# Two units of the second layer's weights are loaded into the first layer's transposed rows, and the own rows are copied later

## The chip, the cores and the metric

The kernel runs on the 8 NeuronCores of one Trainium2 chip. It is written engine by engine, with semaphores set by hand. The metric is the time on the device in microseconds (us) of the slowest core. Each core computes the whole first layer for all 512 tokens, and of the second layer only its own 64 tokens (every eighth one), so the cores don't exchange anything.

## The reference, cut to what matters

The model has two layers on a residual stream x of 512 tokens x 1024. The first is gated linear attention, the second dilated windowed attention in three groups of 16 heads, whose keys and values come from one projection of the normed stream behind the first layer:

```
x = x + gla_mixer(rmsnorm(x, a_norm), ...)            # 4 heads; q, k, v, z, low-rank gate; output projection
kv = rmsnorm(x, kv_norm) @ w_kv                       # keys and values of three groups, 1024 x 12288
h = rmsnorm(x, b_norm);  proj = h @ b_w_in            # queries of three groups and the gate z, 1024 x 8192
for (window, dilation) in ((128, 1), (512, 4), (2048, 16)):
    s = q k / sqrt(128) - slope * distance;  p = softmax(s);  o = p v;  lse
o = sum over groups of softmax(lse) * o;  o = o * silu(z)
x = x + o @ b_w_out;  return rmsnorm(x, final_norm)
```

All weights are float32 and are read once by each core.

## The kernel before, in words

**First layer.** The weights come in units of 1 MB (512 KB for q and k) through two slots of `wstore`. ScalarE rounds a unit into a high part, VectorE subtracts to get the low part, and TensorE makes each product in three passes (high-high, high-low, low-high). The other factor is the transposed stream, `hT` (a high and a low part, 2 MB each; 128 partitions x 8 x 512). The last of the four heads (`head(..., last=True)`) has seven units: two of v, two of the gate z, then three of the output projection. Its eighth product tile (`LAST["ends"][3]` is 8) is the last gate product, and the last that reads `hT` in this layer; the three output projections behind it read other memory.

**Second layer.** `w_second` has 44 units of 2 MB that each core loads in the order `LOADS`, from one queue (SP), into places that are reused. Places 0 to 2 are thirds of `arena`, 3 to 5 of `wstore`, 6 and 7 lie in `arena_f`, 8 is `big`, 9 and 10 (`H_HI`, `H_LO`) are the two halves of `hT`. `USED` is the order in which TensorE reads the units: four of q0 (U_Q0), four of q1, then the absorbed-key units (U_WK) between those of q2, then k2, k1, z, v1, v2, v0 and the output projection (U_OUT). A unit is written here as Q0+0, Q0+1 and so on. `EARLY` gives the places of the first eight units of `USED`; behind those, each unit takes the place that was taken longest ago (`places()`). Three late units have places of their own: V0+3 in `big`, OUT+0 and OUT+1 in `hT`. For a place that has been used, `load_big(u)` waits until the unit that was there before has been read (for a unit that is the first half of a pair, until the first half of its product is done, `pair_read`); for a place used for the first time, a wait stands in the loop over `LOADS[4:]` on line 570.

Before, Q0+0, Q0+1, Q0+2 go to `arena` and Q0+3 to place 6 within the last head; then Q1+0, Q1+1, Q1+2 to `wstore` as its slots come free, and Q1+3 to place 7. The ninth unit, WK+0, takes place 0 again when the first half of the product `q0p0` (that of Q0+0 and Q0+1) is done. Ahead of WK+0 in SP's queue stand eight copies of 32 KB (line 586), the core's own rows of the stream, out of `cls_rows` into `x_own`. ScalarE waits for them before it writes `stage` (the same memory as `cls_rows`) for the first time, at the product k1u0, and VectorE waits for them at the very end.

Between the layers ScalarE and VectorE write the transposed, normed stream into `hT` again, for the scores of the first group. TensorE makes the products `q0p0` and `q0p1` from the own rows; within `q0p0` (`roots_by_token`, behind its sixth step) it makes the product that spreads the roots over the tokens and the first 16 transposes (line 1535, four to each of the four AT banks), within `q0p1` (`rows_and_queries`, behind its second step) the second 16. ScalarE's `transposed` takes the high part out of a bank, VectorE's `transposed_lo` (line 993) the low part, and that frees the bank. ScalarE's copies wait for the root product to be copied out, which is behind the first half of `q0p0`; so `hT`'s high half is written after Q0+0's steps.

Of the kernel before, what the change touches and what calls it, by code (L numbers as in the profile page):

```python
# [76 lines left out]
def adds(pj, at, tiles_of_units, **more):  # L77

    ends = [sum(tiles_of_units[:k + 1]) for k in range(len(tiles_of_units))]
    return dict(more, ends=ends, unit=len(ends), halves=2 * len(ends), pj_slots=len(pj), at_slots=len(at),  # L80
                pj_full=len(pj) - pj.count(None), pj_fd=pj.count("D"),
                at_full=len(at) - at.count(None), at_fa=at.count("A"), at_fd=at.count("D"))
# [9 lines left out]
LAST = adds(PJ_LAST, AT_HEAD, [1, 3, 1, 3, 8, 8, 8], **PER_HEAD)  # L92
# [58 lines left out]
PLACES = 11  # L151
BIG, H_HI, H_LO = 8, 9, 10
LATE = {U_V0 + 3: BIG, U_OUT: H_HI, U_OUT + 1: H_LO}
EARLY = {0: 0, 1: 1, 2: 2, 3: 6, 4: 3, 5: 4, 6: 5, 7: 7}
LOADS = [USED[n] for n in EARLY] + USED[len(EARLY):]


def places():

    place = {USED[n]: p for n, p in EARLY.items()}  # L160
    free = [EARLY[n] for n in range(len(EARLY)) if EARLY[n] not in (6, 7)]
    for u in USED[len(EARLY):]:
        if u == U_V1 + 3:
            free.remove(5)
        if u in LATE:
            place[u] = LATE[u]
            continue
        place[u] = free.pop(0)
        free.append(place[u])
    return place  # L170


PLACE = places()
OWN_ROWS_AHEAD_OF = next(u for u in LOADS[4:] if any(PLACE[w] == PLACE[u] for w in LOADS[:LOADS.index(u)]))


def units_before(u):

    return [w for w in LOADS[:LOADS.index(u)] if PLACE[w] == PLACE[u]]
# [12 lines left out]
class Uses:  # L192
# [17 lines left out]
    def freed(self, name):  # L210
# [4 lines left out]
G_USES = Uses(("roots", "D"), ("q0p0", "D"), ("q0p1", "D"), ("q1p0", "D"), ("q1p1", "D"),  # L215
              *[(f"ab{h}", "D") for h in range(HH)], ("q2p0", "D"), *[(f"ab{h}", "D") for h in range(HH, HEADS)],
              ("q2p1", "D"), ("k2p0", "D"), ("k2p1", "D"), *[(f"k1u{u}", "A") for u in range(4)],
              ("zp0", "D"), ("zp1", "D"), *[(f"v1u{u}", "A") for u in V1_ORDER], ("v2p0", "A"), ("v2p1", "A"),
              ("op0", "D"), ("op1", "D"), ("out", "D"), ("out_right", "D"))
T_USES = Uses(("s00", "A"), ("s01", "D"), ("s02", "A"), ("s03", "D"), ("k1t0", "D"), ("k1t1", "D"), ("k1t2", "D"), ("s1a", "A"), ("s2", "A"),  # L220
              ("k1t3", "D"), ("s1b", "D"),
              *[(f"grp{g}", "D") for g in range(8)], *[(f"pt{g}", "D") for g in range(8)],
              *[(f"ph{b}{k}", "AD"[k % 2]) for b in range(NB) for k in range(4)], ("ot0", "D"), ("ot1", "D"), ("fin", "D"))
# [66 lines left out]
def trunk(nc, x, front_in, w_gate_up, gate_bias_in, w_qk, w_first, w_second, final_norm, masks, core_consts, out):  # L290
    ctx = ExitStack()
    with ctx:
# [139 lines left out]
        pj_full, pj_fd = sem("pj_full"), sem("pj_fd")  # L432
# [15 lines left out]
        g_full, g_fa, g_fd = sem("g_full"), sem("g_fa"), sem("g_fd")  # L448
        t_full, t_fa, t_fd = sem("t_full"), sem("t_fa"), sem("t_fd")
# [75 lines left out]
        @block.sync  # L525
        def _(sp):
            def load(c, k, unit):
                u = c("unit", k)
                slot = c.parity("unit", k, 2)
                if u >= 2:  # L530
                    sp.wait_ge(lo_done, c("halves", 2 * k - 2))
                sp.dma_start(raw[slot][:, 0:unit[1] * unit[2]], unit[0]).then_inc(raw_full[slot], 16)

            def load_big(u):
                if units_before(u):
                    w = units_before(u)[-1]
                    if first_of_pair(w):
                        sp.wait_ge(pair_read, PAIR_PRODUCTS.index(LAST_READER[w]) + 1)
                    else:
                        sp.wait_ge(g_full, G_USES.nth(LAST_READER[w]))  # L540
                sp.dma_start(ring[PLACE[u]], w_second[u]).then_inc(w_in[PLACE[u]], 16)

            sp.dma_start(front[:, :], front_in).then_inc(front_landed, 16)
            for b in range(NB):
                sp.dma_start(x1[:, b, :], x[b * P:(b + 1) * P, :]).then_inc(x_in[b], 16)
            c = Span(B_PRO, PRO)
            load(c, 0, FIRST_QK[0])
            sp.dma_start(wup[0:UP_ROWS, :], w_gate_up).then_inc(wup_in, 16)
            sp.dma_start(gate_bias, gate_bias_in.to_broadcast([P, 512])).then_inc(wup_in, 16)
            load(c, 1, FIRST_QK[1])  # L550
            sp.dma_start(cst[:, :], masks).then_inc(m_in, 16)

            def head(h, c, last=False):
                units = head_units(h, last)
                for k, unit in enumerate(units):
                    if last and k == len(units) - 1:
                        sp.wait_ge(ats, c("ats", 1))
                        sp.wait_ge(at_fd, c("at_fd", NL + 3))
                        for u in LOADS[:3]:
                            load_big(u)  # L560
                        sp.wait_ge(at_full, c("at_full", NL + 7))
                        load_big(LOADS[3])
                    load(c, k, unit)
                if h == 0:
                    sp.dma_start(own_cst[:, :], core_consts).then_inc(m_in, 16)

            turns(head)
            c = Span(B_LAST, LAST)
            head(GH - 1, c, True)
            for u in LOADS[4:]:  # L570
                if not units_before(u):
                    if PLACE[u] == BIG:
                        sp.wait_ge(t_full, T_USES.nth("pt7"))
                    elif PLACE[u] in (H_HI, H_LO):
                        sp.wait_ge(t_full, T_USES.nth("ph33"))
                    elif PLACE[u] == 3:
                        sp.wait_ge(lo_done, c("halves", LAST["halves"]))
                    else:
                        last_of = {4 + c.parity("unit", k, 2): k for k in (5, 6)}
                        sp.wait_ge(pj_full, c("pj_full", LAST["ends"][last_of.get(PLACE[u], 6)]))  # L580
                if u == OWN_ROWS_AHEAD_OF:
                    sp.wait_ge(at_fa, B_MID["at_fa"] + 1)
                    sp.wait_ge(at_fd, B_MID["at_fd"] + 1)
                    for half in range(2):
                        for b in range(NB):
                            sp.dma_start(x_own[OWN * half + QB * b:OWN * half + QB * (b + 1), :],
                                         cls_rows[2 * QB * b:2 * QB * b + QB, 512 * half:512 * (half + 1)]).then_inc(x_own_in, 16)
                load_big(u)
            sp.wait_ge(g_full, G_USES.nth("zp1"))
            for half in range(2):  # L590
                sp.dma_start(fnorm[half * OWN:(half + 1) * OWN, :], final_norm[512 * half:512 * (half + 1)].rearrange(
                    "(a n) -> a n", a=1).to_broadcast([OWN, 512])).then_inc(fn_in, 16)
            sp.wait_ge(y_done, 1)
            for half in range(2):
                sp.dma_start(out[:, 512 * half:512 * (half + 1)], x_own[half * OWN:(half + 1) * OWN, :]).then_inc(out_done, 16)
            sp.wait_ge(out_done, 32)
# [349 lines left out]
        def _(dve):  # L946
# [42 lines left out]
            def transposed_lo(c, p, done, first=0):  # L989
                for k in range(4):  # L990
                    dve.wait_ge(ht_hi, done + 4 * p + k + 1)
                    w = (slice(None), slice(2 * k, 2 * k + 2), slice(256 * p, 256 * p + 256))
                    nc.vector.tensor_tensor(hT[1][w], AT[c.parity("at_slots", first + 4 * p + k, 4)][:, :].rearrange(
                        "p (c t) -> p c t", c=2), hT[0].bitcast(FP)[w], ALU.subtract).then_inc(at_fd, 1)

            nc.vector.memset(tick, 0.0).then_inc(pj_fd, 4)
            c = Span(B_PRO, PRO)
# [229 lines left out]
            c = Span(B_MID, MID)  # L1227
# [19 lines left out]
            dve.wait_ge(g_full, G_USES.nth("roots"))  # L1247
            o = PJ[G_USES.at("roots") % 4]
            nc.vector.tensor_copy(r_row[:, :], o[:, 0:P]).then_inc(g_fd, 1)
            transposed_lo(c, 0, KC, 4)  # L1250

            def turned(name, dst, p):
# [138 lines left out]
            for g in range(8):  # L1391
# [6 lines left out]
                w = (slice(None), slice(max(2 * b - 1, 0), 2 * b + 1), slice(P * half, P * (half + 1)))  # L1398
# [32 lines left out]
            for e, name in enumerate(("out", "out_right")):  # L1431
                dve.wait_ge(g_full, G_USES.nth(name))
                w = slice(256 * e, 256 * (e + 1))
# [6 lines left out]
            s, v_, r, n = AT[T_USES.at("fin") % 4][:, 0:1], var[:, 0:1], rstd[:, 0:1], nwt[:, 0:1]  # L1440
# [593 lines left out]
```

## Time and profile before

| | us |
|---|---|
| median of 3 runs (range) | 666.61 (665.62 to 753.06) |
| the profiled execution | 663.49 |
| its span on the slowest core (core 0) | 661.6 |
| spans of the eight cores | 655.9 to 661.6 |
| busy: TensorE, VectorE, ScalarE, GpSimd | 641.2, 377.7, 245.2, 72.9 |
| bytes loaded by a core | 127.29 MB |

The first layer ends at about 402 us. The span is that of one core from its first to its last instruction; the time of the execution has about 2 us around it. Times given with a row are us from the start of the core's span. `PJ` and `AT` are the two sets of four PSUM banks.

### The profile page before, as it was taken

The page shows a single profiled execution, that of the slowest core. Times are in us where ns is not written, and L with a number is a line of the kernel's source. Part 1 is how long each engine was busy: PE and PEld are TensorE (multiplying, and loading weights), DVE is VectorE, ACT ScalarE, POOL GpSimd, SP SyncE. Part 2 cuts the span into 40 slices and gives each one's busy share as a digit, 9 for nine tenths or more (in the row PEclk, how much of TensorE's full clock was granted, in tenths as well). Part 3 has the DMA queues.
Part 4 walks back from the last instruction along what each step waited for, and adds up shares of the span by engine and source line. Part 5 has one row for each costly group of instructions (what it writes and reads, how often), then busy time and mean ns, then how long its engine had stood idle before and what let it go on. Part 6 is the DMA issues. An engine that isn't in the chain of part 4 may idle for free.

```text
span 661.6 us, 10838 instructions; the slowest of 8 cores (655.9 to 661.6 us)
## 1 busy us (share of the span) xinstructions
PE 641.2 (97%) x4500; PEld 500.6 (76%) x4500; DVE 377.7 (57%) x839; ACT 245.2 (37%) x454; POOL 72.9 (11%) x80
## 2 busy tenths in 40 slices
PE   4999999999999999999999999999998999999996
PEld 4778888888888888888888876668675855559784
DVE  4886567668276866478654766362716647823111
ACT  5666254235262442453424415120314533623000
POOL 0033000150000430003300001051600000000000
PEclk9999999999999999999999999999997999999998
DMA  7412015210133121041329666999999999999780
GB/s 220 170 64 96 33 64 208 95 69 33 33 127 128 63 97 33 18 174 65 124 97 306 236 254 209 333 340 346 342 338 345 343 346 340 339 333 357 262 301 17
DMA packets 12833, 127.29 MB, mean 192 GB/s; under 512 B 1552, under 2 KB 1680, under 8 KB 4080
## 3 DMA queue, kind: packets, MB, share of 16 engines
q1 hardware_dynamic: 12784, 126.59, 56.3%
q8 instruction: 36, 0.59, 0.3%
q14 instruction: 13, 0.11, 0.0%
HBM read 126.06 MB, written 0.26 MB: 191 GB/s over the span
## 4 chain that ended last, share of the span: by engine, by line
PE 81%; DMA 9%; DVE 6%; POOL 2%; ACT 1%; issue 1%; SPq 0%; DVEq 0%
PE PJ L1478 49%; PE AT L1478 9%; DMA arena<-in_w_second 8%; PE PJ L1727 5%; PE AT L1599 3%; PE PJ L1710 2%; PE PJ L1942 2%; PE PJ L1930 2%; POOL x L631 2%; PE PJ L1792 1%; DMA x<-in_x 1%; PE PJ L1739 1%; PE AT L1620 1%; DVE arena_w L1309 1%; DVE big L1354 1%; PE AT L1576 1%
## 5 line engine op out<-in xcount | busy, mean ns | idle before, releaser
L1478 PE MATMUL PJ<-wstore_r,hT_hi 128*128 128x512 f32 x512 | 159.8, 393 | 0.0
L1478 PEld LDWEIGHTS PJ<-wstore_r,hT_hi 128*128 128x128 f32 x512 | 94.6, 188 | 19.0
L646 ACT ACTIVATE wstore_r<-wstore,front 128x128 fp32r<-128x128 f32 (+2 forms) x144 | 78.0, 619 | 65.9 <-PE PJ L1478 65.9
L1478 PE MATMUL PJ<-wstore_r,hT_lo 128*128 128x512 f32 x256 | 99.9, 390 | 0.0
L1478 PE MATMUL PJ<-wstore_r,arena_r 128*128 128x512 f32 x400 | 96.6, 395 | 0.0
L961 DVE SCALAR_TENSOR_TENSOR wstore_r<-wstore,front,wstore_r 128x128 fp32r<-128x128 f32 (+2 forms) x144 | 86.5, 661 | 12.8 <-ACT wstore_r L646 12.7
L1478 PEld LDWEIGHTS PJ<-wstore_r,arena_r 128*128 128x128 f32 x400 | 75.1, 188 | 17.7 <-DVE x L1074 0.2
L612 POOL TENSOR_TENSOR arena<-arena 128x256 f32<-128x256 f32 x28 | 26.6, 951 | 275.9 <-ACT arena L739 229.8
L1074 DVE TENSOR_TENSOR x<-PJ,x 128x512 f32<-128x512 f32 x64 | 42.8, 687 | 23.7 <-PE PJ L1478 23.5
L1478 PEld LDWEIGHTS PJ<-wstore_r,hT_lo 128*128 128x128 f32 x256 | 48.0, 188 | 10.3
L1478 PE MATMUL PJ<-hT_hi,wstore_r 128*128 128x512 f32 x128 | 41.0, 392 | 0.0
L1108 DVE TENSOR_TENSOR arena<-arena 128x256 f32<-128x256 f32 x56 | 23.1, 456 | 10.7 <-PE AT L1599 8.5
L1478 PE MATMUL AT<-arena_r 128*128 128x512 f32 x120 | 27.9, 389 | 0.0
L1478 PEld LDWEIGHTS PJ<-hT_hi,wstore_r 128*128 128x128 f32 x128 | 24.0, 188 | 5.0
L827 ACT ACTIVATE arena_r<-x 128x512 fp32r<-128x512 f32 x16 | 10.1, 632 | 46.9 <-POOL x L631 46.9
L734 ACT ACTIVATE arena<-arena 128x512 f32<-128x512 f32 x28 | 17.6, 627 | 26.6 <-POOL arena L613 26.6
L1599 PEld LDWEIGHTS AT<-arena 128*64 128x64 f32 (+6 forms) x224 | 24.4, 176 | 2.8 <-issue 1.4
L1478 PEld LDWEIGHTS AT<-arena_r 128*128 128x128 f32 x120 | 22.5, 188 | 4.7
L1128 DVE COPY_PREDICATED arena<-cst,AT 64x64 f32<-64x64 int32 (+6 forms) x112 | 18.1, 246 | 13.8 <-issue 13.5
L631 POOL TENSOR_TENSOR x<-x,front 128x512 f32<-128x512 f32 x16 | 21.5, 1376 | 38.9 <-DVE x L1275 38.9
L970 DVE TENSOR_SCALAR small<-small 128x4 f32<-128x4 f32 x6 | 1.0, 169 | 43.3 <-ACT scr L769 42.9
L1478 PE MATMUL PJ<-hT_lo,wstore_r 128*128 128x512 f32 x64 | 24.9, 389 | 0.0
(249 smaller groups left out, 1024.9 us busy)
## 6 DMA issues: line engine op xcount, KB each, us to landing
arena<-in_w_second SPq DMA_DIRECT2D x21, 2048.0 KB, 20.9
wstore<-in_w_second SPq DMA_DIRECT2D x18, 2048.0 KB, 22.2
wstore<-in_w_first SPq DMA_DIRECT2D x24, 1024.0 KB, 4.8
wstore<-in_w_qk SPq DMA_DIRECT2D x8, 512.0 KB, 3.5
arena_f<-in_w_second SPq DMA_DIRECT2D x2, 2048.0 KB, 18.7
hT_store<-in_w_second SPq DMA_DIRECT2D x2, 2048.0 KB, 13.1
x<-in_x SPq DMA_DIRECT2D x4, 512.0 KB, 7.6
big<-in_w_second SPq DMA_DIRECT2D x1, 2048.0 KB, 21.3
```

Of the source, the lines that this page charges most:

```text
L612: pool.tensor_tensor(d[:, :, 0, :], ref, v[:, :, 0, :], ALU.subtract)
L631: pool.tensor_tensor(absorbed_raw(h), absorbed_raw(h), gain[:, G_KV:G_KV + KC].unsqueeze(2).to_broadcast([P, KC, OWN]), ALU.mult).then_inc ...
L646: ins = nc.scalar.activation(dst[:, j, :], src[:, j, :], ACT.Copy, scale=gain[:, unit[3] + j:unit[3] + j + 1])
L734: nc.scalar.activation(ee[:, i % 2, :], ee[:, i % 2, :], ACT.Exp).then_inc(lve, 1)
L961: ins = nc.vector.scalar_tensor_tensor(out=dst[:, j, :], in0=src[:, j, :], scalar=gain[:, unit[3] + j:unit[3] + j + 1], in1=h[:, j, :], op ...
L1074: nc.vector.tensor_tensor(o, PJ[(tile + t) % 4][:, :], o, ALU.add).then_inc(pj_fd, 1)
L1108: ins = nc.vector.tensor_tensor(d, s, e, ALU.mult)
L1128: ins = nc.vector.copy_predicated(atd[s, b, :].rearrange("p (n u l) -> p n u l", u=2, l=L)[:, :, 1, :], m[s].rearrange("p (n u l) -> p n u ...
L1478: ins = nc.tensor.matmul(out_ap, stat_[a], mov[b], start=start and i == 0, stop=stop and i == 2)
L1599: ins = nc.tensor.matmul(o[s, b * 64:b * 64 + 64].rearrange("p (n l) -> p n l", l=LEVELS[i]), d[:, s], q, start=True, stop=True)
L1710: ins = nc.tensor.matmul(o[half_rows(half), :], lhs[:, k, 0:OWN], w[:, k % KHALF, 512 * half:512 * (half + 1)], start=k == 0, stop=k == KC ...
L1727: ins = nc.tensor.matmul(o[QUAD * q:QUAD * (q + 1), 256 * s:256 * (s + 1)], lhs[:, k, QUAD * s:QUAD * (s + 1)], w[:, k % KHALF, cols], sta ...
```

## The change

The first eight places become ten. Q0+0 and Q0+1 go into the two halves of `hT` (places 9 and 10); SP issues them behind the last first-layer load, once the eighth product tile of the last head is done. The four units that are loaded ahead of that load are now Q0+2, Q0+3, Q1+0 and Q1+1; `wstore` takes Q1+2, WK+0 and WK+1. From Q2+2 on the order of loads is the old one, most of them in another place. `OWN_ROWS_AHEAD_OF` was the first unit that reuses a place (WK+0) and is now the third one (WK+2), so the own rows are copied behind Q2+0 and Q2+1, and SP then waits for the first half of `q1p0`. VectorE waits for the end of `q0p0` (which now reads Q0+1 out of `hT`'s low half) before it writes the low parts there.

```diff
-EARLY = {0: 0, 1: 1, 2: 2, 3: 6, 4: 3, 5: 4, 6: 5, 7: 7}
+EARLY = {2: 0, 3: 1, 4: 2, 5: 6, 0: H_HI, 1: H_LO, 6: 3, 8: 4, 9: 5, 7: 7}
 LOADS = [USED[n] for n in EARLY] + USED[len(EARLY):]
...
-    free = [EARLY[n] for n in range(len(EARLY)) if EARLY[n] not in (6, 7)]
+    free = [EARLY[n] for n in range(len(EARLY)) if EARLY[n] < 6]
...
-OWN_ROWS_AHEAD_OF = next(u for u in LOADS[4:] if any(PLACE[w] == PLACE[u] for w in LOADS[:LOADS.index(u)]))
+OWN_ROWS_AHEAD_OF = [u for u in LOADS[4:] if any(PLACE[w] == PLACE[u] for w in LOADS[:LOADS.index(u)])][2]
...
             for u in LOADS[4:]:
-                if not units_before(u):
-                    if PLACE[u] == BIG:
-                        sp.wait_ge(t_full, T_USES.nth("pt7"))
-                    elif PLACE[u] in (H_HI, H_LO):
-                        sp.wait_ge(t_full, T_USES.nth("ph33"))
+                if u in LATE:
+                    sp.wait_ge(t_full, T_USES.nth("pt7" if PLACE[u] == BIG else "ph33"))
+                elif not units_before(u):
+                    if PLACE[u] in (H_HI, H_LO):
+                        sp.wait_ge(pj_full, c("pj_full", LAST["ends"][3]))
                     elif PLACE[u] == 3:
                         sp.wait_ge(lo_done, c("halves", LAST["halves"]))
...
             nc.vector.tensor_copy(r_row[:, :], o[:, 0:P]).then_inc(g_fd, 1)
+            dve.wait_ge(g_full, G_USES.nth("q0p0"))
             transposed_lo(c, 0, KC, 4)
```

## Rows read from the trace of the kernel before

**Rows 1.** The page, busy us (share of the span) and instructions of each engine.
```profile
PE 641.2 (97%) x4500; PEld 500.6 (76%) x4500; DVE 377.7 (57%) x839; ACT 245.2 (37%) x454; POOL 72.9 (11%) x80
```

**Rows 2.** TensorE's waits: who waited for whom, us in total, times, longest.
```profile
PE PJ L1478 <- DVE arena_w L1309: 3.2, 1, 3.2
...
PE PJ L1478 <- DVE wstore_r L1309: 0.8, 1, 0.8
```

**Rows 3.** The chain that ended last, 461 to 575: start, us, what.
```profile
472.29 27.75 DMA arena<-in_w_second
...
504.44 13.96 PE PJ L1478 x48
...
518.83 5.52 PE PJ L1478 x24
...
524.37 23.94 DMA arena<-in_w_second
```

**Rows 4.** Windows: length, engines' busy time, granted clock, DMA share, GB/s.
```profile
374.00:382.00 8.00, 8.00 (x36) 6.48 (x35) 6.30 (x9) 3.16 (x4) 0.00 (x0) 1.00 0.07 31
...
425.00:500.00 75.00, 74.80 (x1152) 53.53 (x1146) 29.86 (x43) 12.36 (x19) 21.48 (x16) 1.00 1.00 341
...
503.40:510.25 6.85, 5.81 (x14) 4.58 (x15) 6.32 (x6) 4.08 (x3) 0.00 (x0) 0.50 1.00 336
```

**Rows 5.** SP's issues in order of time: start, us, line, count.
```profile
360.77 0.33 SPq L532 DMA_DIRECT2D wstore<-in_w_first  x1
382.29 18.06 SPq L541 DMA_DIRECT2D wstore<-in_w_second  x3
...
402.67 5.28 SPq L586 DMA_DIRECT2D x_own<-arena_f  x8
408.00 11.41 SPq L541 DMA_DIRECT2D arena<-in_w_second  x3
...
419.08 0.33 SPq L541 DMA_DIRECT2D arena<-in_w_second  x1
```

**Rows 6.** Issue to landing, us, of those at 360.77, 382.29, 400.02, 408.00, 419.08.
```profile
wstore<-in_w_first SPq DMA_DIRECT2D x1, 1024.0 KB, 15.2
...
wstore<-in_w_second SPq DMA_DIRECT2D x1, 2048.0 KB, 9.9
...
wstore<-in_w_second SPq DMA_DIRECT2D x1, 2048.0 KB, 10.1
...
arena<-in_w_second SPq DMA_DIRECT2D x1, 2048.0 KB, 17.2
...
arena<-in_w_second SPq DMA_DIRECT2D x1, 2048.0 KB, 18.4
```

**Rows 7.** TensorE in order of time: start, us, line, shapes, count.
```profile
364.46 1.79 PE L1478 MATMUL PJ<-wstore_r,arena_r 128*128 128x512 f32 x7
...
411.60 1.93 PE L1727 MATMUL PJ<-arena,arena_f 128*32 128x256 f32 x32
413.35 1.91 PE L1727 MATMUL PJ<-arena,own_cst 128*32 128x256 f32 x32
415.19 1.97 PE L1535 MATMUL AT<-front,big 128*128 128x128 f32 x16
...
436.11 7.09 PE L1792 MATMUL PJ<-arena,x 128*32 128x256 f32 x128
```

**Rows 8.** VectorE in order of time, the first four low parts.
```profile
411.09 2.48 DVE L993 TENSOR_TENSOR hT_lo<-AT,hT_hi 128x512 fp32r<-128x512 f32 x4 [0.83 <-ACT hT_hi L666]
```

**Rows 9.** Core 7's span; cores 4 and 7 at V1+0's product; core 4's window there.
```profile
core 7: 655.9 us, clock 0.997
...
551.92 0.77 PE L1478 MATMUL PJ<-arena_r 128*128 128x512 f32 x1 [1.68 <-DVE arena_w L1309]
...
547.02 0.47 PE L1478 MATMUL PJ<-arena_r 128*128 128x512 f32 x1 [1.74 <-DVE arena_w L1309]
...
543.00:556.00 13.00, 11.32 (x48) 6.13 (x44) 6.19 (x6) 4.20 (x3) 0.00 (x0) 0.87 0.99 340
```

## The prediction

> **What bounds the kernel now.** I began with the page [rows 1]: TensorE is busy 641.2 of 661.6 us, and no other engine comes near. The change adds, removes and shortens no matrix product. It can win only what TensorE loses to waiting or to its clock, in the second layer (from about 402 us), because nothing ahead of it is touched. The list of TensorE's waits [rows 2] has two there: 3.2 us and 0.8 us, each for a split made by VectorE (the first at 504.44, 3.17 in full). The chain of waits [rows 3] tells what stood behind it: the first class key unit (K1+0) was issued at 472.29 and landed 27.75 later, at 500.04; ScalarE's and VectorE's splits follow, and the product starts at 504.44, that is 4.4 us after the landing. TensorE had been ready at 504.44 - 3.17 = 501.27. The windows [rows 4] add a second loss: from 503.40 to 510.25 the granted clock was 0.50, the lower level (1.2 GHz), after TensorE had stood still for 2.1 us. Its cost is in the chain: 48 products took 13.96 us, where the next 24, at full clock, took 5.52 [rows 3]; 13.96 - 11.04 = 2.92 us.
>
> So 3.17 + 2.92 = 6.1 us is there to be had on core 0 up to the next data wait in the chain, and the wait of 0.8, which comes at the second split of value weights, behind VectorE's chain of softmax steps; that chain hangs on the landing of the value unit V1+0 at 524.37 + 23.94 = 548.31 [rows 3].
>
> Why does K1+0 come late? The windows [rows 4] say that the DMA engines are at 1.00 with 341 GB/s from 425 to 500: the stream is full. A unit of 2.097 MB then takes 6.15 us by that rate; 12 units from WK+0 (408.00 + 17.2 = 425.2 [rows 5, 6]) to K1+0 (500.04) give 6.24. But between 374 and 382 the share is 0.07: the engines stand still, as no place is free.
>
> **The change, part by part.**
>
> (1) Two units into the old rows. The queue of SP has its last first-layer load out at 360.77 [rows 5]; the last gate product is done when the next product begins, at 364.46 [rows 7]. Q0+0 and Q0+1 are issued then, behind a backlog that ends at about 376 (360.77 + 15.2 [rows 6]; share 0.07 after 374 [rows 4]). They land at about 382 and 388; their first reader needs own rows that are copied only from 402.67 on [rows 5]. Two issues of 0.33 us on SP delay nothing: its next one is at 382.29 [rows 5]. That one (Q1+2) now lands at 394 instead of 392, its reader comes after 425.
>
> (2) The shift. The three places of wstore take Q1+2, WK+0, WK+1 at the old times (382.29 to 400.02), arena_f's second place takes Q1+3 right behind. The stream is empty when these are in: WK+1 lands at 410.1 as the third of them does now [rows 6], Q1+3 one unit later, 416.3. The next unit, Q2+0, can't come earlier than now: it overwrites Q0+2, whose first half is read by 419.08, the same issue time as before [rows 5]. So the lead that 12.3 us of early loading bought is cut here by an empty stream. Issued into an empty stream a unit landed 9.9 and 10.1 us after its issue [rows 6]; so Q2+0 lands at 419.08 + 9.9 = 429.0, against 419.08 + 18.4 = 437.5 now: **8.5 us ahead**.
>
> (3) The own rows. Eight issues, about 0.66 us each on SP (402.67 to 408.00 [rows 5]), move behind the second q0 product. Between the landings of the third wstore unit (400.02 + 10.1 = 410.1) and WK+0 (425.2) lie two units and the eight copies: 15.1 - 2 x 6.24 = 2.6 us for the copies [rows 5, 6]. Before, they stand ahead of Q2+0, afterwards behind Q2+1, so the lead of everything from WK+2 on is 8.5 - 2.6 = **5.9 us**. On SP they hold WK+2 from 426.0 to about 428; the stream still has Q2+1 to move until 435, so this costs nothing; without that cover it would be 2 us more. Who reads the rows (ScalarE before its first staged copy, VectorE at the end) needs them after 506: free.
>
> (4) From there each unit has the reader that it overwrites now, at the same or an earlier time (V1+3 and V2+0 a half product earlier). With a full stream K1+0 lands at 494.1 and its product could start at 498.5; TensorE is ready at 501.27. The 3.17 us are gone, and with them, as nothing stands still, the low clock: 2.92 more. V1+0 lands at 548.31 - 5.9 = 542.4, its product can start at 546.8. TensorE, 6.1 us ahead, would be ready at 546.6. So the stream decides again: **5.9 us**. The softmax chain that starts from this landing is 5.9 earlier too, and the wait of 0.8 stays. Behind that, loads depend on TensorE's own progress and move along with it.
>
> (5) The new wait of VectorE. It starts the low parts at 411.09 and needs 2.48 for four [rows 8]. With the change it waits until q0p0 is read, 413.35 [rows 7], and ends at 415.9. Behind it in its queue are the turned queries, scaled for the absorbed products, which start at 436.11 [rows 7]: 20 us of slack. TensorE needs the four banks back one after another from 415.19, 0.44 us apart (1.75 for four, [rows 7]); VectorE frees them at 414.0, 414.6, 415.3 and 415.9, needed at 415.2, 415.6, 416.1 and 416.5. Nothing, with a margin of only 0.6. If this cover were gone, each us late is a us on TensorE, at a place where it also delays Q2+0's issue.
>
> Sum on core 0: -5.9. The other cores [rows 9] tell what is left: core 7, without any low clock before the end, is at 655.9; core 4 lost 1.68 more at V1+0. With the same lead they all lose less than they do now, so the slowest ends near 661.6 - 5.9 = 655.7. The profiled execution took 663.49: 663.5 - 5.9 = 657.6. It is 3.1 below the median of the runs shown (666.61); on that footing 660.7, which I take as the forecast. About 2% (13.3 us) is what a measurement of this kernel tells from no change; all of TensorE's waits in this layer and its low clock come to 6.9, so more than 2% faster has no source here.
>
> **The clock, weighed.** The row has 6.85 us at 0.50 and 2.92 us lost. The Trainium skill, "TensorE: Matmul & The Clock Gate" (section "HAM oscillation — how this bites in real kernels"), says that a wait for DMA lets the clock fall back, that each such wait pays for it anew, and it counts half of the time at the lower level as lost: 3.4 instead of 2.92, TensorE's part 6.6 instead of 6.1, and with a second wait still there part of it is paid back. That speaks against the change, as it leaves a wait at V1+0; it is rival A. By that figure the forecast would still be 5.9, bound by the stream.
>
> **The rivals.**
>
> A. A smaller lead, and the clock falls at the second wait. If the copies cost 4 rather than 2.6, or Q2+0's landing 11 rather than 9.9, the lead is 3.5 to 4.5; TensorE arrives 1.6 to 2.6 us too early at V1+0. On core 4 a gap of 1.68 there was followed by a low clock (0.87 over the 13 us from 543: 3.4 us at half), on core 7 one of 1.74 was not [rows 9]. Gain: 4 - 1.7 (half of 3.4) = 2.3; 664.3. For: the margin worked out is 0.2. Against: each term is a row. Chance 0.2.
>
> B. The lead is nothing: the stream's rate falls as all cores stream through 374 to 400 too, or the slowest core is another whose loss lies at its start. 666.6, give or take 1. Against: 341 GB/s are held from 425 to 500, when every core streams its whole share [rows 4]. Chance 0.12.
>
> C. More than forecast: the stream holds a lead of 8 us (the copies fit between), TensorE alone decides, 6.1 and 0.8: 666.6 - 6.9 = 659.7; at most 3.17 + 3.43 + 0.8 = 7.4, should the clock's part be half of the 6.85. Chance 0.13.
>
> D. Slower. Mechanism: VectorE's new wait. If q0p0's end or the start of the low parts is later than the rows give, TensorE stands at the second group of transposes (415.19); if it stands as long as core 0 did at 501, the clock may fall as well, 3 us more; both delay Q2+0's issue. It decides from about 3 us of stall: 3 + 3 eats the 5.9. With 5 us of stall: 666.6 - 5.9 + 8 = 668.7. For: the margin is 0.6 only, and ScalarE's parts on that chain weren't moved. Against: 2.5 us of work starting from a time that TensorE itself sets. Chance 0.05.
>
> **Numbers.** The forecast (5 to 6.5 us less) has 0.5. Range: below, C's best on the profiled footing, 663.5 - 7.4 = 656; above, B on the median's, 667; D and the tails are left out. By 2% (under 653.3, over 679.9): faster 0.03, the same 0.94, slower 0.03.
>
> **What would show it.** In the changed kernel's trace: DMA share near 1 from 364 to 388 instead of 0.07; an empty stretch before 419 that wasn't there; Q2+0 landing near 429; K1+0 near 494; no wait before the first class product and no 0.50 around 503; V1+0 landing near 542.4 with a wait of under 1 us; VectorE's four low parts from 413.4; no wait at the second transposes. Wrong would be: a wait before 420, a low clock around 547, or K1+0 no earlier than 498.

## The result, and the profile after

The changed kernel is 0.86% faster: the ratio to the kernel before is 0.9914 (95% interval 0.9891 to 0.9936), about 5.7 us, with undisturbed executions of 659.67 and 660.80 against 665.45 to 666.61. (Two of its four executions took 696 us with some cores at a lower mean clock, 0.92 to 0.97, and such executions are left out here and below, so that the median over all four, 678.45, says nothing of the change.) The change was measured twice more beside the experiments, on two chips: 0.9898 (0.9882 to 0.9915) and 0.9902 (0.9871 to 0.9933). The forecast was 660.7 with a range of 656 to 667. The time lies inside it; some of the steps that led there did not hold.

The profiled execution took 660.80, against 663.49, so the two profiles are only 2.7 us apart, and not 5.7. Its cores, from the view of spans and granted clock; the slowest is now core 3:

```profile
core 0: 656.8 us, clock 0.995
core 1: 651.9 us, clock 0.997
...
core 3: 659.0 us, clock 0.990
```

The windows of core 3 (length, busy times of TensorE, its weight load, VectorE, ScalarE and GpSimd, granted clock, DMA share, GB/s), to be read beside [rows 4]:

```profile
374.00:382.00 8.00, 8.00 (x36) 6.48 (x35) 6.30 (x9) 3.16 (x4) 0.00 (x0) 1.00 1.03 352
...
416.00:419.00 3.00, 3.00 (x52) 1.97 (x54) 2.97 (x7) 1.64 (x4) 0.00 (x0) 1.00 0.00 0
425.00:500.00 75.00, 74.81 (x1152) 53.59 (x1148) 32.72 (x45) 16.07 (x21) 21.48 (x16) 1.00 1.00 332
501.00:510.00 9.00, 9.00 (x39) 7.33 (x40) 7.71 (x8) 6.56 (x4) 0.00 (x0) 1.00 0.99 331
547.40:554.20 6.80, 5.60 (x13) 4.46 (x14) 6.44 (x11) 1.02 (x2) 0.00 (x0) 0.50 0.98 328
```

The hole at 374 to 382, a stretch in which the stream of loads stood idle, is filled (DMA share 0.07 before), and a new one has opened at 416 to 419, where no place is free. Behind it the stream is full again. At 501 to 510 TensorE is busy all the time at full clock; the low clock has moved to 547. Core 0 has it there too, for half as long:

```profile
547.50:550.90 3.40, 3.40 (x8) 2.63 (x9) 3.09 (x4) 0.00 (x0) 0.00 (x0) 0.50 0.95 328
```

SP's issues in order of time, and for five of them (364.42, 364.79, 418.77, 471.97, 518.26) the time from issue to landing, beside [rows 5, 6]:

```profile
364.42 1.07 SPq L541 DMA_DIRECT2D hT_store<-in_w_second  x2
382.06 17.98 SPq L541 DMA_DIRECT2D wstore<-in_w_second  x3
...
418.77 3.78 SPq L541 DMA_DIRECT2D arena<-in_w_second  x2
422.65 6.74 SPq L586 DMA_DIRECT2D x_own<-arena_f  x8
429.43 0.56 SPq L541 DMA_DIRECT2D arena<-in_w_second  x1
```
```profile
hT_store<-in_w_second SPq DMA_DIRECT2D x1, 2048.0 KB, 18.3
...
hT_store<-in_w_second SPq DMA_DIRECT2D x1, 2048.0 KB, 23.9
...
arena<-in_w_second SPq DMA_DIRECT2D x1, 2048.0 KB, 10.6
...
wstore<-in_w_second SPq DMA_DIRECT2D x1, 2048.0 KB, 23.2
...
arena<-in_w_second SPq DMA_DIRECT2D x1, 2048.0 KB, 25.9
```

The two early units land at 382.7 and 388.7, Q2+0 at 418.77 + 10.6 = 429.4, K1+0 at 471.97 + 23.2 = 495.2, V1+0 at 518.26 + 25.9 = 544.2. What is left to wait for is V1+0, as the list of waits and the chain of core 3 show (start, us, what), beside [rows 2, 3]:

```profile
PE PJ L1479 <- DVE arena_w L1310: 2.1, 1, 2.1
```
```profile
518.26 25.93 DMA arena<-in_w_second
...
544.22 1.92 ACT arena_r L853
...
546.17 2.30 DVE arena_w L1310
...
548.60 8.35 PE PJ L1479 x24
...
566.59 5.48 PE PJ L1479 x24
```

The 24 products of v1u0 take 8.35 us, the next 24 of the same kind 5.48: the low clock. On core 0, whose V1+0 landed at 543.0, the same wait is 0.9 us.

### The profile page after: what moved, and what is told of

Read it like the earlier page. It is cut to its first block, busy times and chain, and to the rows that moved or that the text cites. A ratio compares the mean times of both kernels' runs of the same rounds, so it can differ in the third digit from the quotient of the medians.

```text
span 659.0 us, 10841 instructions; the slowest of 8 cores (651.9 to 659.0 us)
## 1 busy us (share of the span) xinstructions
PE 640.5 (97%) x4500; PEld 500.5 (76%) x4500; DVE 377.6 (57%) x839; ACT 245.4 (37%) x454; POOL 73.1 (11%) x80
## 4 chain that ended last, share of the span: by engine, by line
PE 86%; DMA 5%; DVE 3%; POOL 3%; ACT 1%; issue 1%; POOLq 0%; SPq 0%; DVEq 0%
PE PJ L1479 50%; PE AT L1479 11%; PE PJ L1728 6%; DMA arena<-in_w_second 4%; PE AT L1600 3%; POOL x L631 3%; PE PJ L1740 2%; PE PJ L1711 2%; PE PJ L1943 2%; PE PJ L1931 2%; PE AT L1621 1%; DMA x<-in_x 1%; PE AT L1577 1%; PE AT L1546 1%; PE AT L1536 1%
## 5 line engine op out<-in xcount | busy, mean ns | idle before, releaser
L1479 PEld LDWEIGHTS PJ<-wstore_r,hT_lo 128*128 128x128 f32 x256 | 48.0, 188 | 10.2
L1108 DVE TENSOR_TENSOR arena<-arena 128x256 f32<-128x256 f32 x56 | 22.6, 448 | 10.7 <-PE AT L1600 8.5
L1128 DVE COPY_PREDICATED arena<-cst,AT 64x64 f32<-64x64 int32 (+6 forms) x112 | 18.1, 246 | 13.7 <-issue 13.6
```

The lines of the kernel that those rows point to most:

```text
L1108: ins = nc.vector.tensor_tensor(d, s, e, ALU.mult)
L1128: ins = nc.vector.copy_predicated(atd[s, b, :].rearrange("p (n u l) -> p n u l", u=2, l=L)[:, :, 1, :], m[s].rearrange("p (n u l) -> p n u ...
L1479: ins = nc.tensor.matmul(out_ap, stat_[a], mov[b], start=start and i == 0, stop=stop and i == 2)
```

## The experiments

Theory (stream): all that the change does is to bring the second layer's units in earlier, from K1+0 to V1+0; TensorE's first data wait goes, and with it the low clock behind it. Rivals: the later own rows, the number of early units, VectorE's wait, the clock by itself.

**The change again.** The ratios above.

> The changed kernel itself, beside the others on one chip. Stream theory (the gain is how much earlier the loads land from K1+0 to V1+0, and TensorE's wait and low clock at the first class product go with it): the slowest core 5 to 7 us under the kernel before, K1+0 landing near 494, and a short wait of TensorE at V1+0's product (546.5) on the slow-starting cores, where the stream still decides. Rival (the gain is a lucky profile of a noisy kernel): a ratio whose interval holds 1.

Measured: 0.9898 (0.9882 to 0.9915). The wait at V1+0 stands on the late cores here too: core 1, 661.8 us, waited 2.3 us, its V1+0 landed at 546.8. Four cores of this execution are at 653.0 to 654.6, one of each pair (0 and 1, 2 and 3, and so on). Their partners, at 656.1 to 661.8, issued Q0+0 1.1 to 3.3 us later, each counted from its own core's start, and got V1+0 4 to 6 us later.

**The own rows in front.**

```diff
-OWN_ROWS_AHEAD_OF = [...][2]
+OWN_ROWS_AHEAD_OF = [...][0]
```

> The changed kernel, but the own rows are copied ahead of Q2+0 instead of behind Q2+1, into the stretch 416 to 419 in which the stream is empty. Stream theory: the copies (about 2.6 us of the stream) then cost nothing, the lead from WK+2 on is 8 to 8.5 us instead of 5.9, V1+0 lands near 540 on core 0 and 541 on core 3, no wait of TensorE and no low clock at 546; the slowest core 2 to 4 us under the changed kernel, ratio to before about 0.987. Rival (the copies cost only what they hold SP, which has slack in either place): the same time as the changed kernel, within 0.5 us, and V1+0's landing unchanged.

Measured: 0.9895 (0.9877 to 0.9914), times 659.7 to 663.3 against 660.9 to 663.6 of the changed kernel on the same chip. The expected 2 to 4 us didn't come. Two cores with the same start of loads can be laid side by side: core 1 of the changed kernel and core 0 of this one. SP's issues, and the landing of WK+2, first the changed kernel, then this one:

```profile
420.40 3.78 SPq L541 DMA_DIRECT2D arena<-in_w_second  x2
424.28 5.59 SPq L586 DMA_DIRECT2D x_own<-arena_f  x8
429.92 0.56 SPq L541 DMA_DIRECT2D arena<-in_w_second  x1
...
arena<-in_w_second SPq DMA_DIRECT2D x1, 2048.0 KB, 15.1
```
```profile
403.95 5.06 SPq L586 DMA_DIRECT2D x_own<-arena_f  x8
420.36 7.24 SPq L541 DMA_DIRECT2D arena<-in_w_second  x3
...
arena<-in_w_second SPq DMA_DIRECT2D x1, 2048.0 KB, 17.5
```

429.92 + 15.1 = 445.0 with the copies between Q2+1 and WK+2; the third issue here, at 427.2, + 17.5 = 444.7 without them. So eight copies cost the full stream 0.3 us, not 2.6. From the same rows: Q2+0 landed at 431.1 in both (420.4 + 10.7), WK+2 13.6 us later without any copy between, where two units at 6.2 are 12.4. The other 1.2 us come without any copy, behind a hole: the first unit lands quickly and the second one 7.1 us after it. I had put this down to the copies. That leaves 1.1 of the 2.6, and it is core 0's alone: the same two landings, 15.1 us apart there, are 12.9 to 14.1 apart on the other seven cores of the profile before. V1+0 landed at 519.85 + 26.93 = 546.8 here, at 520.65 + 26.17 = 546.8 there.

**One early unit instead of two.** The second rows of `hT` stay free, WK+1 goes where Q0+1 was:

```diff
-EARLY = {2: 0, 3: 1, 4: 2, 5: 6, 0: H_HI, 1: H_LO, 6: 3, 8: 4, 9: 5, 7: 7}
+EARLY = {1: 0, 2: 1, 3: 2, 4: 6, 0: H_HI, 5: 3, 6: 4, 8: 5, 7: 7}
...
-OWN_ROWS_AHEAD_OF = [...][2]
+OWN_ROWS_AHEAD_OF = [...][3]
```

> Only one unit (Q0+0, into the high half) goes into the transposed rows; the others move up one place, WK+1 takes the place of Q0+1 as soon as q0p0 has read it (413), Q2+0 that of Q0+2 (419); own rows ahead of WK+2 as in the changed kernel. Stream theory: with two early units the stream stands empty until 419, so the second buys nothing: with one, WK+1 fills 413 to 423, Q2+0 still lands near 429, K1+0 and V1+0 as in the changed kernel; time within 1 us of it (5 to 6.5 under before). Rival (each early unit is worth its own load time): half of the lead, K1+0 landing near 497, time 2.5 to 3.5 under before.

Measured: 0.9911 (0.9895 to 0.9927), times 661.6 to 664.0. The window of its core 6 shows why so little is lost: in place of the hole the stream is at work.

```profile
412.00:423.00 11.00, 11.00 (x183) 6.96 (x184) 6.26 (x11) 3.15 (x7) 2.50 (x2) 1.00 0.92 332
```

In time the second early unit is worth 0.9 us by the two ratios (0.9911 and 0.9898), which their intervals don't tell from nothing. In landings it is worth more than that. Cores of the two kernels on this chip that issued Q1+3 within 0.1 us of each other got K1+0 1.6 to 3.5 us later with one early unit, and V1+0 1.9 to 4.8 us later (core 0 here: 494.1 and 544.8; core 7 of the changed kernel: 492.4 and 542.9). TensorE waited for V1+0's split on all eight cores here, 1.5 to 3.5 us. So the hole at 416 takes back a good part of the second unit's 6 us, but not all of it, and neither the expected nothing nor the rival's half of the lead is what came.

**Only the later own rows, in the kernel before.**

```diff
-OWN_ROWS_AHEAD_OF = next(...)
+OWN_ROWS_AHEAD_OF = [...][2]
```

> The kernel before, with the own rows copied ahead of the third load that reuses a place (Q2+0) instead of the first; nothing else. Stream theory: the stream is full from 400 on, the copies take their 2.6 us out of it in either place, so K1+0 lands as before (500.0 on core 0) and the time is that of before within 0.7 us. Rival (a good part of the gain is the later copies, as WK+0 is no longer held behind eight issues of SP): 2 us or more under before, K1+0 landing at 498 or earlier.

Measured: 1.0005 (0.9992 to 1.0018), and K1+0 landed at 500.8 to 501.3 on its late cores 1, 4 and 6. That part of the change is worth nothing alone.

**The second wait filled.** In front of v1u0 (in the second run below in front of k1u0, in the kernel before):

```diff
+                if n == 4:
+                    for i in range(8):
+                        nc.tensor.matmul(o[:, :], cls[0][:, i % 4, :], cls[1][...], start=True, stop=True)
```

> The changed kernel; in front of the product v1u0 TensorE makes eight products of 128x512 (about 1.84 us) out of parts that lie ready, into the bank that v1u0 then starts afresh, while it waits for V1+0's split. Clock theory (the wait left at V1+0 costs a late-starting core its 2.1 to 2.3 us and again half of 3.4 to 6.8 us at the lower clock): the filled wait keeps the clock up, so a late core gains 1.7 to 3.4 us, a core that doesn't wait loses 1.8; the slowest core 1.5 to 3 us under the changed kernel, ratio to before about 0.987. Rival (the low clock is hidden by other waits, or comes anyway): no gain, 0 to 1.8 us over the changed kernel.

> The kernel before with the same eight products in front of k1u0, at the first class product. It takes the low clock there away and leaves the loads alone. If the change won by the wait and the clock together, as worked out (3.17 + 2.92 on core 0), this alone gives back up to 2.9 us on a late core at 501, but V1+0's landing at 548 is unmoved, so TensorE only waits longer there: the time stays that of before within 1 us, with a wait of 2 to 3 us at V1+0 and a low clock there. Rival (the clock alone is a good part of the change's gain): 2 us or more under before.

Both ran on a chip that granted less of the clock: the kernel before took 680.8 there. Measured: 1.0023 (1.0001 to 1.0044) and 1.0027 (1.0000 to 1.0053). The window of the first one's slowest core:

```profile
480.00:600.00 120.00, 120.00 (x779) 79.94 (x772) 59.73 (x100) 43.38 (x56) 0.00 (x0) 0.81 0.85 297
```

TensorE is busy without a hole at 0.81 of the clock, and it is the stream that idles (0.85). Its list of waits has no data wait in the second layer, nor has that of the other run, whose loads are those of the kernel before. So the fillers filled nothing and cost their own time, about 1.8 us; the question of the clock wasn't put by these runs. They show something else: where TensorE is that much slower, the loads of the kernel before are in time already.

**Less to load.**

```diff
+                n = UE if u in (U_Z, U_Z + 1) else 2 * UE
-                sp.dma_start(ring[PLACE[u]], w_second[u]).then_inc(w_in[PLACE[u]], 16)
+                sp.dma_start(ring[PLACE[u]][:, 0:n], w_second[u][:, 0:n]).then_inc(w_in[PLACE[u]], 16)
```

Half of each row of Z+0 and Z+1 is not loaded, so these products are made partly from old bytes.

> The changed kernel with only the first half of each row of Z+0 and Z+1 loaded (one unit of bytes, 2 MB, less in the stream ahead of V1+0; the other half of these weights is what lay there before). Stream theory: V1+0 lands about 6 us earlier in relation to K1+0, no core waits at V1+0 any more and no clock falls at 547; the slowest core 4 to 6 us under the changed kernel, ratio to before about 0.982. Rival (TensorE and the chain of softmax steps decide already): within 1 us of the changed kernel.

Measured on the same slower chip: 1.0001 (0.9989 to 1.0013). Six us more of lead, and nothing gained. The same was repeated with the change and the filler:

> The changed kernel once more, beside the two below. On a chip that holds the full clock (granted 0.99): ratio 0.990 to the kernel before, as twice measured, V1+0 landing at 542 to 546 with a wait there on the late-starting cores. On a chip that grants 0.81 of the clock from about 445 to 605, as the one of the last runs did: TensorE reaches the first class product and V1+0's product some 4 to 9 us later than on the other, behind the landings of the kernel before too, so by the stream theory the earlier loads are worth nothing: ratio 0.999 to 1.002. Rival (the gain comes in another way than the landings): 0.990 on either chip.

> The changed kernel with eight products of 128x512 (1.84 us) made in front of v1u0, while V1+0's split is awaited; the last time it ran where TensorE didn't wait at all. With the full clock, clock theory: the low clock at 547 goes, a late core gains 1.7 to 3.4 us, a core that doesn't wait loses 1.8, the slowest 1.5 to 3 us under the changed kernel (ratio to before 0.986 to 0.988). Rival (the stream decides alone, the clock's part is caught by waits behind): within 0.7 us of the changed kernel. Where the chip grants 0.81: about 2 us over the changed kernel.

> The changed kernel with half of each row of Z+0 and Z+1 left out of the loads (one unit of bytes less ahead of V1+0; those weights are then partly old bytes); the last time it ran where TensorE decided alone. With the full clock, stream theory: V1+0 lands near 537 to 540, no core waits at 546 and no clock falls there, slowest core 4 to 6 us under the changed kernel (ratio to before 0.981 to 0.984). Rival (TensorE and the softmax chain already decide): within 1 us of the changed kernel. Where the chip grants 0.81: the same as the changed kernel.

This chip held the full clock. Measured: the change 0.9902 (0.9871 to 0.9933), the filler 0.9900 (0.9847 to 0.9952), the half units 0.9887 (0.9840 to 0.9935); times 658.5 to 659.1, 657.9 and 659.5, and 656.5 to 659.5. The changed kernel had hardly a wait at V1+0 here to begin with; core 0 over V1+0's product:

```profile
540.00:560.00 20.00, 20.00 (x90) 11.27 (x87) 14.94 (x41) 8.12 (x12) 0.00 (x0) 1.00 1.00 345
```

With the half units the chain of the slowest core has no DMA in it from 515 to 560 at all, only TensorE. By the ratios the half units are worth 1 us more than the change; the intervals would allow 4. But no core at full clock, in either trace, waits for a class weight here, so there was no wait left to take away. The 4 to 6 us that I expected did not come on this chip; that the clock costs what the wait leaves on a late core is left to the trace of the changed kernel, since neither filler ran where there was a wait to fill.

**The same lead without the change, and the wait alone.** In the kernel before, half of Q2+2 and Q2+3 is left out of the loads; and in the kernel before, `dve.wait_ge(g_full, G_USES.nth("q0p0"))` is added ahead of the first low parts.

> The kernel before, order and places untouched, with half of each row of Q2+2 and Q2+3 left out of the loads (one unit of bytes, 2 MB, less ahead of K1+0; those weights are then partly old bytes). Stream theory (all that the change does is to bring K1+0 and V1+0 in some 5 us earlier): the same lead without any early unit, without the later copies and without VectorE's wait gives the same gain, ratio 0.989 to 0.992 where the full clock is granted. K1+0 lands near 494 on a core that starts late. Rival (the gain has to do with the order of loads, the places or the own rows): ratio 0.997 or more. Where a chip grants 0.81 of the clock: 1.000 by either.

> The kernel before with VectorE's new wait for the end of q0p0 alone. As worked out, the four low parts move from 411.1 to 413.4 and are done at 415.9, each bank free before TensorE's second transposes need it: no wait of TensorE around 415, ratio 1.000, within 0.5 us of the kernel before. Rival (the margin of 0.6 is not there): a wait of TensorE at 415 to 417 of up to 2 us, which delays the release of the q0 places too, ratio 1.002 to 1.006.

Both came to a chip with the lower clock again (before: 681.0). Measured: 0.9999 (0.9987 to 1.0010) for the lead, 1.0010 (0.9998 to 1.0022) for the wait. The first agrees with the runs above that a lead is worth nothing there. Where the clock is full, it stays untested whether the same lead without the change gives the same gain. The second does answer its question. Until 440 that chip's clock is full, and the trace has VectorE and TensorE there just as worked out:

```profile
416.05 2.48 DVE L993 TENSOR_TENSOR hT_lo<-AT,hT_hi 128x512 fp32r<-128x512 f32 x4 [3.35 <-PE PJ L1728]
```
```profile
415.80 1.91 PE L1728 MATMUL PJ<-arena,own_cst 128*32 128x256 f32 x32
417.64 1.97 PE L1536 MATMUL AT<-front,big 128*128 128x128 f32 x16
419.54 1.93 PE L1728 MATMUL PJ<-arena,own_cst 128*32 128x256 f32 x32
```

The low parts start 0.2 us after q0p1's first products and TensorE goes through the second 16 transposes without a stop.

## Why the prediction was right, and where it was not

- **Where the time is.** Right: the first class product was the place. On the core that was read, the wait of 3.17 us and the low clock behind it are gone, and core 0 went from 661.6 to 656.8.
- **(1), the early units.** Right: 382.7 and 388.7 against 382 and 388, the DMA share 1.03 against 0.07.
- **(2), the hole and Q2+0.** Right, 429.4 against 429.0. The run with one early unit agrees: with the hole filled by WK+1, half of the early loading gives K1+0 only 1.6 to 3.5 us later, where a whole unit is 6.2.
- **(3), the copies.** The term was mis-sized. They cost 0.3 us, not 2.6. The 2.6 came from two landings of one core behind a stream that had stood empty: 1.2 of it belongs to that, 1.1 to this core alone. That core 0's lead was near the 5.9 all the same is in part luck, as some time is lost behind the new hole too. K1+0 landed at 493.3 there (6.8 earlier) and at 495.2 on core 3 (2.9 earlier); over the eight cores it came 0.9 to 10.2 us earlier, 5.3 on average, and V1+0 4.2.
- **(4), V1+0.** The mechanism was right, the stream decides there again, but the margin wasn't: I had 0.2 us of wait and no low clock. Core 0 waited 0.9 and had the low clock for 3.4 us, core 3 waited 2.1 and had it for 6.8. That is what rival A describes, on the slowest core, in the first profile and in the first repeat, and not in the second repeat. The wait of 0.8 us behind the softmax steps, said to stay, is gone on cores 0 and 3; cores 5 and 6 have one of 0.8.
- **The other cores.** This step failed. I gave all of them the lead of core 0 and took the slowest to end at 661.6 - 5.9 = 655.7. It ended at 659.0: core 3, which had been at 660.3, and the profiled execution took 660.80 and not 657.6. The timed runs gained 5.7 us. That this is so close to the forecast 5.9 is in part luck, as the single terms missed by more, in both directions.
- **(5), VectorE's wait.** Right, by the trace (413.29 against 413.35, no wait of TensorE) and by the wait alone. Rival D is out.
- **Rival B**'s figure, nothing gained, though not its mechanism, is what the chips show that grant 0.81 for about 160 us of the second layer: four kernels with less to load or an added filler showed 0.9999 to 1.0027 there. The changed kernel itself wasn't run on such a chip, so its ratio there is inferred. **Rival C** had the wrong mechanism: with the copies in front, the landings came only 0.3 us earlier. But in the second repeat TensorE alone did decide, as C says, and the gain was 6.5 us (0.9902 of 664.8), near C's 6.9. No profile of the kernel before was taken there, so the lead on that chip isn't known.

What stays open: the clock's own part, and whether a lead of the same size without the change would do at full clock. The Trainium skill, "TensorE: Matmul & The Clock Gate" ("HAM oscillation — how this bites in real kernels"), counts half of the time at the lower level as lost. Core 3's trace agrees: 8.35 - 5.48 = 2.87 us were lost where 6.8 us were at 0.50, and TensorE was busy in 5.60 of them, of which half is 2.8. Whether keeping TensorE at work through the wait saves it wasn't shown. A kernel that makes the eight copies twice, which would have priced them a second time, gave no time.

## What to carry to other kernels

A place that is idle early is worth only what the stream can still use when the places behind it run out: find the next hole before you count an early load at its full length, and then follow the lead to the next wait. A cost read off two landings right behind an idle stretch of the queue holds what that stretch does to them; take it from two runs that differ in that work alone, or at least from several cores. A gain worked out on one core is not that of the slowest: work it out for each core that is near the end. What a wait for data costs depends on the compute clock of the chip at hand: where it was 0.81 for 160 us, the same loads were in time.

## What the runs showed of the hardware

On two of the chips the granted clock went to 0.81 on all cores for about 160 us, from 444 to 469 until 605 to 631 in the execution of the filler, with TensorE busy before, in and after it:

```profile
400.00:440.00 40.00, 39.63 (x622) 24.46 (x624) 16.86 (x45) 11.07 (x23) 3.62 (x2) 1.00 0.73 245
...
640.00:670.00 30.00, 30.00 (x420) 24.65 (x418) 2.77 (x4) 0.60 (x1) 0.00 (x0) 1.00 0.80 267
```

With it the kernel before took 680.8, against 666.1 on the first chip, and 0.81 is neither of the two levels, 1.2 and 2.4 GHz. The Trainium skill ("TensorE: Matmul & The Clock Gate", "Seeing it yourself") tells of a peak-current limiter that takes a die to 13/16 of the clock once three of its cores run dense products, and holds it there while the load lasts. The 0.81 agrees with it; that it holds while the load lasts does not, as TensorE was busy all the time from 640 to 670 at 1.00.

And of the two cores of a pair, the one that starts its loads a little later, counted from its own start, gets them later still. In the changed kernel's first repeat cores 0 and 1 issued Q0+0 3.2 us apart and had V1+0 5.5 us apart; in the first profile cores 2 and 3 were 2.6 and 5.1 us apart. In both executions the slowest core is the later one of its pair.
